# Expert loop of a mixture-of-experts layer: the turn of the gated rows moved into the next entry's up products, down products in one piece, two banks for the first tile's up products

## The chip, the cores and the metric

The kernel runs on one core of one Trainium2 chip. The metric is the device time of one launch in microseconds (us). Before the change it is 2559.64 us, the median of three runs (2558.33 to 2562.93).

## What is computed

One decoder layer over 1024 tokens of width 1024: three gated token mixers, then a mixture of 64 experts of which each token uses 8, and a shared expert. All arithmetic is in float32. The part that the change touches is the expert loop:

```python
def body(y, xs_b):
    rt, rw, e = xs_b                       # rows of tokens, their weights, the expert
    xb = h_pad[rt]
    hid = jax.nn.silu(xb @ w1[e]) * (xb @ w3[e])
    ob = (hid @ w2[e]) * rw[:, None]
    return y.at[rt].add(ob.astype(y.dtype)), None
```

w1[e] and w3[e] are 1024 x 256, w2[e] is 256 x 1024: 3 MB for each expert.

## The kernel before, in words

Each engine has its own program, written out by hand, and they meet at semaphores. The last third of the kernel, from about 1585 us on, is the expert loop. It runs over entries: one entry is one expert with up to 256 of its tokens, in a first tile of 128 and, for more than 128 tokens, a second tile. A tile of at most 64 tokens is "half": its products then use half of the array's columns, the up products in `up_half` and the down products in `down_half`. This run has 67 entries with 93 tiles, 63 full and 30 half.

For entry i the engines do this:

- SyncE (SP) loads the weights: `load_up` (w1 and w3, two transfers of 1 MB) into one of four buffers, `load_down` (w2, 1 MB) into one of two. Ahead of `load_down` for entry i-2 it waits for `e_O[0]`, the end of the down products of entry i-4, and ahead of `load_up` for entry i it waits for `e_hT[0]`, the turned rows of entry i-4.
- GpSimd (POOL) gathers the token rows (L779) four entries ahead, and adds the weighed results to the output with a scatter (L784).
- VectorE (DVE), in this order: `hidden_rows` of entry i (L2694, silu times the w3 half, reads the bank of the up products), `turn_rows` of entry i+2 (L2637), the list of tokens, `weigh` of entry i-1 (L2665, or L2669 and L2671 for a half tile), `take_list`.
- ScalarE (ACT): silu of entry i (L1931), then the copy of the turned rows from PSUM bank 1 into `hidT` (L1934).
- TensorE (PE), in `pe_item`: the up products of entry i (L1466, or L1471 for a half tile), 8 steps of k for each tile, into bank 4 for the first tile and bank 5 for the second; then `downs_begin` of entry i-1: the second tile's down products if there is one, and half of the first tile's (L1516, or L1522 for a half tile); then `turn_hidden` of entry i (two transposes for each tile, L1560, or one for a half tile, L1564), which waits for `e_hid`, the gated rows; then `downs_end` of entry i-1, the other half of the down products.

One product in float32 stands in the trace as two records, or as four for a half tile's k step: a full tile's up products are 16 records, a half tile's 32, and the first tile's down products are 8 records, 4 in each piece.

Before the change PE cannot start the up products of entry i+1 until the gated rows of entry i are there, since the transposes wait for them and stand ahead in its program. That also keeps bank 4 free of a clash: DVE has read it before PE writes it again.

Of the kernel before, what the change touches and what calls it, by code (L numbers as in the profile page):

```python
# [24 lines left out]
ALU = mybir.AluOpType  # L25
# [11 lines left out]
def layer_kernel(nc, a, out):  # L37
# [24 lines left out]
    with ctx:  # L62
# [202 lines left out]
        def bank_free(u):  # L265

            n = unit_count(u)
            if U_S <= u < U_C:
# [71 lines left out]
        e_T, e_red, e_idx, e_lists, e_sc = (sem("e_" + n) for n in ("T", "red", "idx", "lists", "sc"))  # L340
        to_clear = [*e_xg[0], *e_xg[1], *e_H, *e_si, *e_hid, *e_hT, *e_hc, *e_O, *e_ob,
                    e_T, e_red, e_idx, e_lists, e_sc, *e_w[2:], *e_v[2:]]
# [101 lines left out]
        def _(sp):  # L444
# [121 lines left out]
            with sp.Fori(1, NI // 4) as it:  # L566
                with sp.If(tokens(sp, 4 * it - 2) > 0):
                    for q in range(4):
                        i = 4 * it + q
                        with sp.If(tokens(sp, i) > 0):  # L570
                            sp.wait_ge(e_hT[0], i - 2)
                            load_up(expert_of(sp, i, NE - 1), q)
                        sp.nop()
                        with sp.If(tokens(sp, i - 2) > 0):
                            sp.wait_ge(e_O[0], i - 2)
                            load_down(expert_of(sp, i - 2, NE - 1), q % 2)
                        sp.nop()
                sp.nop()
# [345 lines left out]
        def _(pe):  # L924
# [526 lines left out]
            out_bank = (6, 2)  # L1451
# [13 lines left out]
            def up(j, h, r, k):  # L1465
                return t.matmul(bank(4 + j), xgT[r][:, k, P * j:P * (j + 1)], up_piece(h, r, k), start=(k == 0), stop=(k == KD - 1))  # L1466

            def up_half(j, b, k):
                w = w13[b][:, :, k, :].rearrange("p w (n f) -> p f w n", f=FK)
                for f in range(FK):  # L1470
                    mm = t.matmul(psum[HALF * f:HALF * (f + 1), 4 + j, :].rearrange("p (w n) -> p w n", w=2)[:, :, 0:P],  # L1471
                                  xgT[b % 2][:, k, P * j:P * j + HALF], w[:, f, :, :], start=(k == 0), stop=(k == KD - 1))
                return mm

            def up_half_first(b):
                for k in range(KD):
                    mm = up_half(0, b, k)
                mm.then_inc(e_H[0], 1)
# [6 lines left out]
            def up_first(n, h, r):  # L1485

                with pe.If(n > HALF):
                    for k in range(KD):
                        mm = up(0, h, r, k)
                    mm.then_inc(e_H[0], 1)  # L1490
                with pe.Else():
                    with pe.If(h > 0):
                        up_half_first(2 + r)
                    with pe.Else():
                        up_half_first(r)
                    pe.nop()
                pe.nop()
# [52 lines left out]

            def downs_end(n, p):
                with pe.If(n > HALF):
                    down(0, p, 1).then_inc(e_O[0], 1)
                with pe.Else():
                    down_half(0, p, 1).then_inc(e_O[0], 1)
                pe.nop()
# [31 lines left out]
            def pe_item(it, h, r):  # L1588
                i = pe.snap(4 * it + 2 * h + r)
                n = pe.snap(n_now)  # L1590
                before, now = pe.snap(i + 1), pe.snap(i + 2)
                with pe.If(n > 0):
# [8 lines left out]
                    up_first(n, h, r)  # L1601
# [10 lines left out]
                pe.nop()  # L1612
                with pe.If(pe.snap(n_last) > 0):
                    downs_end(pe.snap(n_last), 1 - r)
# [16 lines left out]
        def _(act):  # L1631
# [298 lines left out]
            def silu(j):  # L1930
                s.activation(sg[:, j, :], bank(4 + j)[:, 0:FF], ACT.Silu).then_inc(e_si[j], 1)  # L1931
# [10 lines left out]
            def act_item(it, q):  # L1942
# [38 lines left out]
        def _(dve):  # L1981
# [711 lines left out]
            def hidden(j):  # L2693
                v.tensor_tensor(hid[j], sg[:, j, :], bank(4 + j)[:, FF:2 * FF], ALU.mult).then_inc(e_hid[j], 1)  # L2694

            def hidden_rows(n, now):
                dve.wait_ge(e_si[0], now)
                hidden(0)
                with dve.If(n > P):
                    wide.up()  # L2700
                    wide.wait(e_si[1])
                    hidden(1)
# [41 lines left out]
            def dve_pair(it):  # L2744

                for p in range(2):
                    i = 2 * it + p
                    n = dve.snap(n_now)
                    with dve.If(n > 0):
                        hidden_rows(n, dve.snap(i + 2))  # L2750
# [50 lines left out]
```

## Time and profile before

| | |
|---|---|
| median of three runs | 2559.64 us |
| the profiled execution, first to last instruction | 2559.0 us |
| PE busy | 2430.9 us (95%) |
| DVE busy | 1184.1 us (46%) |
| POOL busy | 641.5 us (25%) |
| ACT busy | 483.6 us (19%) |
| mean granted TensorE clock | 0.984 of full |
| moved by DMA | 437.49 MB, mean 171 GB/s |
| chain that ended last, share on PE | 83% |

A busy time is the sum of an engine's instruction records; PE's records overlap a little, since matmuls are pipelined. The gap in which an engine did nothing stands in brackets behind an instruction in the timeline, with the instruction or transfer that ended it; "issue" is a gap in which the engine waited for nothing that the profile shows (its sequencer was still fetching, branching or loading registers), and "remote" is a release that the profile could not place.

### The profile page before, as it was taken

The numbers are of one execution on the slowest core, as the hardware profiler recorded it, in microseconds if no ns is written. First come the engines' busy times: TensorE is split into PE (matmuls) and PEld (weight loads), VectorE is DVE, ScalarE is ACT, GpSimd is POOL, SyncE is SP. The second block draws the span as 40 slices with busy tenths as digits, with TensorE's granted clock in tenths as the row PEclk, the third lists the DMA queues.
The fourth block names the chain that finished last, engine by engine and source line by source line (L and its number), as shares of the span: only waits on it lengthen the run. The fifth ranks groups of instructions, "written<-read, shape, count | busy, mean of one in ns | idle before, by whom it ended". The sixth has DMA issues, their size and how long they took to land.

```text
span 2559.0 us, 32436 instructions
## 1 busy us (share of the span) xinstructions
PE 2430.9 (95%) x8542; PEld 1183.9 (46%) x8543; DVE 1184.1 (46%) x2728; ACT 483.6 (19%) x892; POOL 641.5 (25%) x653
## 2 busy tenths in 40 slices
PE   6999999999999999999999999999998998998997
PEld 3444444555545565565444553344443443443443
DVE  3466232666645656763355764233333333333332
ACT  3311001444431233332111122000000000000000
POOL 0000000000021000001111535455445445534441
PEclk9999999999999999999999999999999999999999
DMA  8221335342362422223334125788799799989894
GB/s 258 64 52 41 77 84 147 103 136 95 114 163 70 99 59 74 78 95 119 108 111 127 67 89 196 241 288 257 240 315 311 236 307 356 335 263 355 307 298 100
DMA packets 122932, 437.49 MB, mean 171 GB/s; under 512 B 22204, under 2 KB 24460, under 8 KB 97120
## 3 DMA queue, kind: packets, MB, share of 16 engines
q1 hardware_dynamic: 78208, 306.91, 34.6%
q0 software_dynamic: 44640, 129.49, 19.6%
q8 instruction: 49, 0.80, 0.1%
q14 instruction: 35, 0.29, 0.0%
HBM read 369.72 MB, written 73.93 MB: 173 GB/s over the span
## 4 chain that ended last, share of the span: by engine, by line
PE 83%; DVE 7%; another core or an unknown queue 3%; issue 2%; DMA 2%; ACT 1%; SPq 1%; POOL 0%; ACTq 0%; DVEq 0%; POOLq 0%
PE psum L986 21%; PE psum L1466 17%; PE psum L1516 8%; PE psum L1071 8%; PE psum L1317 6%; PE psum L1334 3%; PE psum L1471 3%; PE psum L1274 2%; PE psum L1522 2%; PE psum L1378 2%; PE psum L1142 2%; PE psum L1152 2%; PE psum L1161 1%; PE psum L1401 1%
## 5 line engine op out<-in xcount | busy, mean ns | idle before, releaser
L986 PE MATMUL psum<-mem 128*128 128x512 f32 x1536 | 691.3, 595 | 1.3 <-DMA mem<-in_w_in 1.1
L1466 PE MATMUL psum<-mem 128*128 x1008 | 451.6, 604 | 7.5 <-issue 7.1
L779 POOL DMA_INDIRECT mem<-h_d,idx x312 | 317.5, 1018 | 395.3 <-DVE idx L2716 274.9
L986 PEld LDWEIGHTS psum<-mem 128*128 128x128 f32 x1536 | 279.8, 191 | 295.0 <-issue 291.7
L1466 PEld LDWEIGHTS psum<-mem 128*128 128x128 f32 x1008 | 193.8, 194 | 265.1 <-issue 264.9
L2694 DVE TENSOR_TENSOR mem<-mem,psum 128x256 f32<-128x256 f32 x93 | 39.1, 422 | 491.9 <-ACT mem L1931 448.2
L1516 PE MATMUL psum<-mem 128*128 128x512 f32 x504 | 245.9, 620 | 2.5 <-issue 1.3
L1071 PE MATMUL psum<-mem 128*128 128x512 f32 x448 | 192.8, 592 | 0.0
L784 POOL DMA_INDIRECT out_x<-mem,put x93 | 142.0, 1527 | 134.7 <-issue 86.9
L1931 ACT ACTIVATE mem<-psum 128x256 f32<-128x256 f32 x93 | 35.7, 385 | 720.3 <-PE psum L1466 371.6
L1317 PE MATMUL psum<-mem 128*128 128x512 f32 x384 | 165.0, 592 | 0.0
L1516 PEld LDWEIGHTS psum<-mem 128*128 128x128 f32 x504 | 91.8, 195 | 110.0 <-issue 109.6
L1071 PEld LDWEIGHTS psum<-mem 128*128 128x128 f32 x448 | 84.9, 190 | 105.7 <-issue 105.0
L1705 ACT ACTIVATE mem<-psum 128x512 f32<-128x512 f32 x96 | 57.1, 596 | 337.6 <-PE psum L986 334.6
L1471 PE MATMUL psum<-mem 128*64 128x256 f32 x960 | 116.5, 394 | 2.5 <-issue 2.4
L2665 DVE SCALAR_TENSOR_TENSOR mem<-psum,lst,mem 128x1024 f32<-128x1024 f32 x63 | 80.8, 1283 | 76.0 <-PE psum L1516 55.7
L1317 PEld LDWEIGHTS psum<-mem 128*128 128x128 f32 x384 | 72.9, 190 | 91.4 <-issue 91.4
L1334 PE MATMUL psum<-mem 128*128 128x512 f32 x256 | 112.3, 593 | 0.0
L2637 DVE STREAM_TRANSPOSE mem<-mem 128x1024 f32<-128x1024 f32 (+1 forms) x93 | 96.7, 1061 | 24.3 <-issue 21.1
L1471 PEld LDWEIGHTS psum<-mem 128*64 128x64 f32 x960 | 66.1, 136 | 63.5 <-issue 28.1
L743 POOL DMA_INDIRECT list_d<-mem x64 | 67.8, 1060 | 66.0 <-DVE mem L2509 48.9
L623 POOL DMA_DIRECT2D mem<-in_ada_w x16 | 14.3, 892 | 253.3 <-DVE mem L2032 243.4
(403 smaller groups left out, 2509.5 us busy)
## 6 DMA issues: line engine op xcount, KB each, us to landing
mem<-in_exp_w SPq DMA_DIRECT2D x201, 1024.0 KB
mem<-in_w_in SPq DMA_DIRECT2D x16, 2048.0 KB, 14.2
proj_d<-mem SPq DMA_DIRECT2D x104, 256.0 KB, 2.0
mem<-in_ada_w POOLq DMA_DIRECT2D x16, 1024.0 KB, 6.2
mem<-proj_d POOLq DMA_DIRECT2D x56, 256.0 KB, 2.9
mem<-proj_d POOLq DMA_DIRECT2D x20, 512.0 KB, 5.8
mem<-in_ada_w SPq DMA_DIRECT2D x4, 2048.0 KB, 23.0
mem<-in_w_branch SPq DMA_DIRECT2D x3, 2048.0 KB, 8.1
```

What stands on the lines that cost most here:

```text
L743: g.indirect_dma_start(list_d, bass.IndirectOffsetOnAxis(ap=dest[:, i, k:k + 1], axis=0), pay[:, i, k, :], None, bounds_check=P * NE * NT ...
L779: g.indirect_dma_start(x[:, 2 * P * n:2 * P * (n + 1)], None, h2_q, bass.IndirectOffsetOnAxis(ap=idx[:, p, j, n:n + 1], axis=0), bounds_ch ...
L784: return g.indirect_dma_start(y_out, bass.IndirectOffsetOnAxis(ap=i[0:n], axis=0), x[0:n], None, bounds_check=T - 1, oob_is_err=True, comp ...
L986: mm = t.matmul(bank(unit_bank(u)), l, r, start=(k == 0), stop=(k == KD - 1))
L1071: mm = t.matmul(bank(x), l[:, k, :], r[:, k, :], start=first and k == 0, stop=(k == 3), skip_group_check=not first)
L1317: mm = t.matmul(bank(n % 3), w[:, k, j * P:(j + 1) * P], yT[br][:, k, half * BW:(half + 1) * BW], start=(k == 0), stop=(k == 3))
L1334: mm = t.matmul(bank(half + 2 * (i == 1)), hT[:, k, i * P:(i + 1) * P], slot(("wo", half))[:, k, :], start=(k == 0), stop=(k == KD - 1))
L1466: return t.matmul(bank(4 + j), xgT[r][:, k, P * j:P * (j + 1)], up_piece(h, r, k), start=(k == 0), stop=(k == KD - 1))
L1471: mm = t.matmul(psum[HALF * f:HALF * (f + 1), 4 + j, :].rearrange("p (w n) -> p w n", w=2)[:, :, 0:P], xgT[b % 2][:, k, P * j:P * j + HALF ...
L1516: mm = t.matmul(bank(out_bank[j] + half), hidT[p][:, k, P * j:P * (j + 1)], w2[p][:, k, half * BW:(half + 1) * BW], start=(k == 0), stop=( ...
L2637: return v.transpose(xgT[p][:, :, P * j:P * j + 32 * groups].rearrange("p k (g b) -> p g k b", g=groups), xg[j][p][:, 0:2 * P * groups].re ...
L2665: v.scalar_tensor_tensor(out=ob[j][p], in0=banks(out_bank[j], 2), scalar=lst[:, p, j:j + 1], in1=g2b, op0=ALU.mult, op1=ALU.mult).then_inc ...
```

## The change

PE's `pe_item` gets another order. The up products of the first tile are cut after five of the eight k steps (`up_begin`, `up_end`). Between the two pieces PE now turns the gated rows of entry i-1, not those of entry i behind its own up products. The down products of entry i-1 then run in one piece (`downs`) behind all up products of entry i. After the last entry the loop's tail turns that entry's rows before its down products.

Since the up products of entry i+1 now start before DVE and ACT need have read those of entry i, the first tile's products alternate between banks 4 and 0 with the parity of the entry; the second tile's stay in bank 5. ACT counts a new semaphore `e_up` behind its silu, and SP's `load_up` waits for that in place of `e_hT[0]`.

```diff
-                            sp.wait_ge(e_hT[0], i - 2)
+                            sp.wait_ge(e_up, i - 3)
...
-            out_bank = (6, 2)
+            out_bank, up_banks = (6, 2), ((4, 0), (5, 5))
+            UP_AHEAD = 5
...
+            def up_begin(n, h, r):
+
+                with pe.If(n > HALF):
+                    for k in range(UP_AHEAD):
+                        up(0, h, r, k)
+                with pe.Else():
+                    with pe.If(h > 0):
+                        up_half_begin(2 + r)
+                    with pe.Else():
+                        up_half_begin(r)
+                    pe.nop()
+                pe.nop()
+
+            def up_end(n, h, r):
+
+                with pe.If(n > HALF):
+                    for k in range(UP_AHEAD, KD):
                         mm = up(0, h, r, k)
                     mm.then_inc(e_H[0], 1)
...
-            def downs_begin(n, p, loads, now):
+            def downs(n, p, loads, now):
...
                     down(0, p, 0)
+                    down(0, p, 1).then_inc(e_O[0], 1)
...
                         pe.wait_ge(e_w[r], 32 * (it + 1))
                         pe.sem_inc(e_go, 1)
                     pe.nop()
-                    up_first(n, h, r)
+                    up_begin(n, h, r)
+                pe.nop()
+                with pe.If(pe.snap(n_last) > 0):
+                    turn_hidden(pe.snap(n_last), before)
+                pe.nop()
+                with pe.If(n > 0):
+                    up_end(n, h, r)
                     with pe.If(n > P):
                         up_second(n, h, r)
                     pe.nop()
                     pe.reg_mov(n_now, tokens(pe, i + 1))
                 pe.nop()
                 with pe.If(pe.snap(n_last) > 0):
-                    downs_begin(pe.snap(n_last), 1 - r, 32 * it + 16 * h + 16 * r, before)
-                pe.nop()
-                with pe.If(n > 0):
-                    turn_hidden(n, now)
-                pe.nop()
-                with pe.If(pe.snap(n_last) > 0):
-                    downs_end(pe.snap(n_last), 1 - r)
+                    downs(pe.snap(n_last), 1 - r, 32 * it + 16 * h + 16 * r, before)
                 pe.nop()
                 pe.reg_mov(n_last, n)
...
             with pe.If(pe.snap(n_last) > 0):
-                downs_begin(pe.snap(n_last), 1, 16 * (NI // 2), NI + 1)
-                downs_end(pe.snap(n_last), 1)
+                turn_hidden(pe.snap(n_last), NI + 1)
+                downs(pe.snap(n_last), 1, 16 * (NI // 2), NI + 1)
...
-                silu(0)
+                silu(0, q % 2)
                 with act.If(n > P):
                     wide.up()
                     wide.wait(e_H[1])
-                    silu(1)
+                    silu(1, q % 2)
                 act.nop()
+                act.sem_inc(e_up, 1)
```

## Rows read from the trace of the kernel before

**Rows 1.** Groups by line, 1650 to 2559 us: busy, mean ns, idle before, releaser

```profile
L1522 PE MATMUL psum<-mem 128*64 128x512 f32 x232 | 63.9, 638 | 11.1 <-issue 6.2 <-DMA mem<-in_exp_w 3.0 <-DVE mem L2665 1.6
L1560 PE MATMUL psum<-ident,mem 128*128 128x128 f32 x118 | 22.3, 289 | 1.4 <-DVE mem L2694 1.3
L1564 PE MATMUL psum<-ident,mem 128*128 128x128 f32 x29 | 9.6, 331 | 43.4 <-DVE mem L2694 36.8 <-issue 6.5
```

**Rows 2.** Timeline of PE and ACT, entry of one full tile: start, us, gap

```profile
1884.73 7.03 PE L1466 MATMUL psum<-mem 128*128 x16
1891.60 1.88 PE L1516 MATMUL psum<-mem 128*128 128x512 f32 x4
1893.32 0.39 PE L1560 MATMUL psum<-ident,mem 128*128 128x128 f32 x2
1893.74 0.39 ACT L1934 ACTIVATE mem<-psum 128x256 f32<-128x256 f32 x1 [1.56 <-PE psum L1560]
```

**Rows 3.** Timeline, all engines, entry of one half tile with the longest stall

```profile
1972.58 1.98 PE L1516 MATMUL psum<-mem 128*128 128x512 f32 x4
...
1982.51 0.39 ACT L1931 ACTIVATE mem<-psum 128x256 f32<-128x256 f32 x1 [14.48 <-remote]
1983.40 0.47 PE L1564 MATMUL psum<-ident,mem 128*128 128x128 f32 x1 [8.84 <-DVE mem L2694]
1983.67 2.37 DVE L2637 STREAM_TRANSPOSE mem<-mem 128x1024 f32<-128x1024 f32 x2 [0.32 <-issue]
1983.81 3.77 PE L1516 MATMUL psum<-mem 128*128 128x512 f32 x4
...
1987.38 8.09 PE L1466 MATMUL psum<-mem 128*128 x16
...
1987.62 1.28 DVE L2665 SCALAR_TENSOR_TENSOR mem<-psum,lst,mem 128x1024 f32<-128x1024 f32 x1 [1.40 <-PE psum L1516]
```

**Rows 4.** Timeline of PE: the other waits of over 3 us at the turn

```profile
1612.40 0.70 PE L1560 MATMUL psum<-ident,mem 128*128 128x128 f32 x2 [5.39 <-DVE mem L2694]
...
1795.04 0.48 PE L1564 MATMUL psum<-ident,mem 128*128 128x128 f32 x1 [4.80 <-DVE mem L2694]
...
1916.53 0.47 PE L1564 MATMUL psum<-ident,mem 128*128 128x128 f32 x1 [4.21 <-DVE mem L2694]
...
2170.21 0.47 PE L1564 MATMUL psum<-ident,mem 128*128 128x128 f32 x1 [6.51 <-issue]
...
2364.01 0.48 PE L1564 MATMUL psum<-ident,mem 128*128 128x128 f32 x1 [5.70 <-DVE mem L2694]
2375.39 0.47 PE L1564 MATMUL psum<-ident,mem 128*128 128x128 f32 x1 [3.42 <-DVE mem L2694]
...
2479.24 0.48 PE L1564 MATMUL psum<-ident,mem 128*128 128x128 f32 x1 [5.60 <-DVE mem L2694]
```

**Rows 5.** Timeline of PE, a full entry whose predecessor is half

```profile
2143.48 1.08 PE L1522 MATMUL psum<-mem 128*64 128x512 f32 x4
2144.49 0.51 PE L1560 MATMUL psum<-ident,mem 128*128 128x128 f32 x2
2145.26 1.08 PE L1522 MATMUL psum<-mem 128*64 128x512 f32 x4 [0.27 <-issue]
2147.10 3.85 PE L1471 MATMUL psum<-mem 128*64 128x256 f32 x32 [0.76 <-issue]
```

**Rows 6.** Timeline of PE, a half second tile's down products in one piece

```profile
1879.10 1.94 PE L1522 MATMUL psum<-mem 128*64 128x512 f32 x8
```

**Rows 7.** Stretches: us, busy of PE PEld DVE ACT POOL, granted clock, DMA share, GB/s

```profile
1800.00:1900.00 100.00, 98.76 (x300) 44.10 (x299) 32.36 (x65) 7.04 (x20) 42.52 (x36) 1.00 0.83 260
...
2140.00:2175.00 35.00, 23.58 (x104) 9.77 (x103) 11.30 (x26) 2.09 (x6) 21.50 (x20) 0.89 1.03 381
2340.00:2380.00 40.00, 26.82 (x130) 11.21 (x127) 14.40 (x35) 1.99 (x6) 23.34 (x22) 0.85 1.03 377
```

**Rows 8.** What SP waited for in its queue, 1650 to 2559: total, times, longest

```profile
SPq L435 <- PE psum L1516: 301.0, 36, 15.5
```

More of the change, by code:

```diff
@@ L339, in layer_kernel @@
         e_v += [sem(f"e_v{b}") for b in (2, 3)]
-        e_T, e_red, e_idx, e_lists, e_sc = (sem("e_" + n) for n in ("T", "red", "idx", "lists", "sc"))
+        e_T, e_red, e_idx, e_lists, e_sc, e_up = (sem("e_" + n) for n in ("T", "red", "idx", "lists", "sc", "up"))
         to_clear = [*e_xg[0], *e_xg[1], *e_H, *e_si, *e_hid, *e_hT, *e_hc, *e_O, *e_ob,
-                    e_T, e_red, e_idx, e_lists, e_sc, *e_w[2:], *e_v[2:]]
+                    e_T, e_red, e_idx, e_lists, e_sc, e_up, *e_w[2:], *e_v[2:]]
         s_tform, TF0 = s_rs, 1
@@ L1465, in up @@
             def up(j, h, r, k):
-                return t.matmul(bank(4 + j), xgT[r][:, k, P * j:P * (j + 1)], up_piece(h, r, k), start=(k == 0), stop=(k == KD - 1))
+                return t.matmul(bank(up_banks[j][r]), xgT[r][:, k, P * j:P * (j + 1)], up_piece(h, r, k), start=(k == 0), stop=(k == KD - 1))
             def up_half(j, b, k):
@@ L1470, in up_half, with up_half_begin, up_half_end @@
                 for f in range(FK):
-                    mm = t.matmul(psum[HALF * f:HALF * (f + 1), 4 + j, :].rearrange("p (w n) -> p w n", w=2)[:, :, 0:P],
+                    mm = t.matmul(psum[HALF * f:HALF * (f + 1), up_banks[j][b % 2], :].rearrange("p (w n) -> p w n", w=2)[:, :, 0:P],
                                   xgT[b % 2][:, k, P * j:P * j + HALF], w[:, f, :, :], start=(k == 0), stop=(k == KD - 1))
                 return mm
-            def up_half_first(b):
-                for k in range(KD):
+            def up_half_begin(b):
+                for k in range(UP_AHEAD):
+                    up_half(0, b, k)
+            def up_half_end(b):
+                for k in range(UP_AHEAD, KD):
                     mm = up_half(0, b, k)
@@ L1483, in up_half_second @@
                 mm.then_inc(e_H[1], 1)
-            def up_first(n, h, r):
+            def up_begin(n, h, r):
                 with pe.If(n > HALF):
-                    for k in range(KD):
+                    for k in range(UP_AHEAD):
+                        up(0, h, r, k)
[8 more added lines that the diff above has]
+                with pe.If(n > HALF):
+                    for k in range(UP_AHEAD, KD):
                         mm = up(0, h, r, k)
@@ L1590, in pe_item @@
                 n = pe.snap(n_now)
-                before, now = pe.snap(i + 1), pe.snap(i + 2)
+                before = pe.snap(i + 1)
                 with pe.If(n > 0):
@@ L1928, in _, with silu @@
                     s.activation(tokens4[32 * i:32 * i + 32, g, :], column(32 * g, 32, 0), ACT.Copy)
-            def silu(j):
-                s.activation(sg[:, j, :], bank(4 + j)[:, 0:FF], ACT.Silu).then_inc(e_si[j], 1)
+            up_banks = ((4, 0), (5, 5))
+            def silu(j, p):
+                s.activation(sg[:, j, :], bank(up_banks[j][p])[:, 0:FF], ACT.Silu).then_inc(e_si[j], 1)
             def hidden_turned(j, p, n):
@@ L2691, in _, with hidden, hidden_rows @@
             dve.wait_ge(s_ys[1], 16 * (NT // 2))
-            def hidden(j):
-                v.tensor_tensor(hid[j], sg[:, j, :], bank(4 + j)[:, FF:2 * FF], ALU.mult).then_inc(e_hid[j], 1)
-            def hidden_rows(n, now):
+            up_banks = ((4, 0), (5, 5))
+            def hidden(j, p):
+                v.tensor_tensor(hid[j], sg[:, j, :], bank(up_banks[j][p])[:, FF:2 * FF], ALU.mult).then_inc(e_hid[j], 1)
+            def hidden_rows(n, now, p):
                 dve.wait_ge(e_si[0], now)
-                hidden(0)
+                hidden(0, p)
                 with dve.If(n > P):
@@ L2701, in hidden_rows @@
                     wide.wait(e_si[1])
-                    hidden(1)
+                    hidden(1, p)
                 dve.nop()
```

11 lines of the change are left out of this document (3 added, 8 removed).

## The prediction

> **What bounds the kernel now.** I read the loop's groups by line first. The up and down products themselves stand idle almost nowhere. PE's idle time sits ahead of the transposes: 43.4 us in front of the 29 transposes of half tiles and 1.4 us in front of the full ones, from 1650 us on [rows 1]. The timeline of a full entry shows why full entries don't suffer: 16 up records start at 1884.73, the down products at 1891.60, so 0.43 us a record; the transposes come at 1893.32, behind 1.7 us of down products, and the gated rows are there by then [rows 2]. The reader should compare the half entry: its transposes wait 8.84 us, since ACT's silu begins at 1982.51 only, although the up products had given way to down products at 1972.58. From silu to transposes it is then 0.9 us (1982.51 to 1983.40) [rows 3]. So the wait isn't work on ACT or DVE: the count of the finished up products reaches ACT up to about 10 us late, and the profile names no cause ("remote"). I call this the late count. Eight waits at a turn are over 3 us, 44.5 us together with the 8.84 [rows 3, 4]; with small ones the loop has 50.2 us of them (43.4 + 1.4 in the window, and the 5.39 ahead of it).
>
> Two costs hang on these waits. Behind a long one the four down records take 3.77 us in place of 1.88 and the next 16 up records 8.09 in place of 7.03 [rows 2, 3]: the granted clock has fallen to its lower level, 1.2 GHz (its mean is 0.85 to 0.89 over stretches with such waits, 1.00 over one without [rows 7]). That is about 2.9 us for each of eight. And where the previous entry is half, a piece of its down products covers only about 0.9 us: from 2143.48 to the next entry at 2147.10 it is 3.6 us [rows 5], while the same eight records in one piece take 1.94 us [rows 6].
>
> DMA isn't the bound over the whole loop (share 0.83 in a quiet stretch), but it is where half entries follow each other: 1.03 in both 2140 to 2175 and 2340 to 2380, at 377 to 381 GB/s [rows 7]. There PE even waits for weights, 3.0 us ahead of half down products [rows 1].
>
> **The turn, moved.** The transposes of entry i now stand behind all down products of entry i-1 and five eighths of the next entry's first tile. Added cover over before: four down records, 1.7 us full or 0.9 half (as 1.94 / 2 from rows 6), plus five k steps, 10 x 0.43 = 4.3 us full [rows 2] or 20 of 32 records of 3.85 us, 2.4 us half [rows 5]. So 6.0 us (full down, full next), 5.2 (half, full), 4.1 (full, half), 3.3 (half, half). Against the eight waits, with the neighbours that the timeline shows:
> - 5.39, 4.80, 5.60 (6.0 each): gone, 3.42 (5.2): gone, 4.21 (4.1): 0.1 left;
> - 8.84 (6.0): 2.8 left; 6.51 (5.2): 1.3 left; 5.70 (3.3): 2.4 left.
> Left 6.6 of 50.2, won about 44 us. That takes the late count to be as late as before.
>
> What is late next at those places is DVE. Down products of entry i wait for `e_ob`, the weighing of entry i-1, and DVE does that behind the gated rows and `turn_rows`: 2.37 + 1.28 us plus small steps, about 4 us from 1983.40 on [rows 3]. Before, 3.85 to 7 us of up products lay between. Now only three k steps do, 2.6 us full or 1.4 half. So each of the four late places loses a further 1.5 to 2 us: -6.
>
> **The clock.** Eight times 2.9 us is 23; where 1.3 to 2.8 us of wait remain some of it may too, so I take 17.
>
> **Down products in one piece.** Sixteen entries have a half predecessor whose four-record pieces stand on both sides of a turn. The pair of rows above gives 3.6 - 1.9 - 0.2 (transposes) = 1.5 us at one; others have a shorter gap at the end, and I take 1.0: +16.
>
> **Banks and semaphores.** The other bank for odd entries costs nothing; a product into bank 0 is the same instruction. DVE reads the bank that PE no longer writes. For SP, the wait ahead of `load_up` never shows: what SP waits for are the down products (301.0 us behind L1516 [rows 8]), since `load_down` stands ahead of the next `load_up` in its queue. So neither the earlier `e_up` nor the later transposes move a load; with everything behind it, SP gets going as soon as down products end, as before. ACT's added count is one register-free step behind a silu, in front of a wait: nothing. ACT's copy of the turned rows is now due within three k steps. It starts 0.42 us after the transposes and takes 0.39 (1893.32 to 1894.13) [rows 2], 0.8 of 2.6 us, or of 1.4 where the entry is half: covered, with 0.6 us to spare in the worst case.
>
> **Branches.** PE's sequencer now branches between the two pieces of the up products. No row shows that path. Its price lies between nothing, where queued matmuls cover it, and the whole of an entry's end path: there 0.9 us of half down products don't cover it and leave 0.76 us, so about 1.6 us [rows 5]. Full pieces (4.3 and 2.6 us) cover it. The last three k steps of a half tile (1.4 us) nearly do. For 16 half-first entries I take 0.4 us each, -6; the ends are 0 and 26. The tail of the loop loses some 1 us, as the last entry's turn and copy stand alone.
>
> **DMA.** In the two saturated stretches lie three of the waits (6.51, 5.70, 3.42; 11.9 us won by the list above), their clock (8.7 less what remains) and some pieces, about 25 us of the gain. PE can't run ahead of the weights there for long. Loads already in flight give some room: I take off 9, the ends being 0 and 20.
>
> **Sum.** 44 - 6 + 17 + 16 - 6 - 1 - 9 = 55 us. From the profiled execution's 2559.0, which lies 0.6 us under the median, that is 2504.0; I forecast 2504.5 us for the median.
>
> A rule of the Trainium skill speaks against the DMA term. Its page "DMA: Bandwidth & Descriptors", section "Issuing engines are not separate DMA queues", says that transfers of SP and GpSimd run on the same 16 engines and interleave. By it, gathers and scatters that a faster PE asks for sooner would push the weights back, and the whole 25 us of the two stretches would be lost: 2495 (the sum without the DMA term) + 25, near 2520. The rows agree so far that the share is 1.03 there; they don't show how much room the buffers give.
>
> **Rivals.**
> - *DMA takes over*: weights and gathers set the pace in all stretches with half entries, and only isolated waits (5.39, 4.80, 5.60 and 6.0 of the 8.84, 22 us, and 11 of clock) are won, less 6 for branches: 27 us, about 2532. For: share 1.03. Against: 0.83 elsewhere.
> - *The late count follows PE*: if the count is held by PE's own queue until PE runs dry, the longer run only makes the count later, the wait stays as long, and just the one-piece gain is left, 16 - 7: 2550. For: the waits end without a cause in the profile. Against: a lateness tied to a busy DMA fits the places (the two stretches, 75 us of some 950, hold three of the eight).
> - *The branches and the copy decide (slower)*: one mechanism. PE's sequencer waits for ACT's copy before it issues the down products; if branch path plus copy exceed the 2.6 us of the three k steps, each entry pays. It decides from 2.6 us; the known parts are 0.8 + 1.6 = 2.4. At 1 us over in all 67 entries that is 67 us against 55: about 2571.
> - *The clock hovers*: by the skill's page "TensorE: Matmul & The Clock Gate", section "A second HAM failure mode: psum-queue depth-cycling", short idle gaps between groups that cycle through banks can make the clock swing. As a mechanism here: 16 half-first entries at the lower level would add 3.85 us each, 62 us, and the result would be about 2566. Gaps of 0.3 to 0.8 us stand in the trace now, and the clock stays at 1.00 from 1800 to 1900 [rows 7].
> - *It changes nothing*, gains and new waits cancel: within 5 us.
>
> **Chances.** Forecast (2480 to 2524) 0.66; DMA takes over (to 2545) 0.15; late count follows PE 0.07; nothing 0.04; branches 0.06; clock 0.02. Faster by over 0.2% (5.1 us, what a measurement of this kernel can tell from no change) is forecast, DMA and nearly all of the late count: 0.87; within 0.2%: 0.05; slower: 0.08. The range 2475 to 2540 holds the forecast's cases and most of the DMA case. Its low end is a sum with full branches' cover and no DMA loss (2504 - 15, and another 14 for gaps too small to have a term), its high end the sum with their far ends (2504 + 26 - 6 + 20 - 9, which is 2535) and a little more.
>
> **What would show it.** Right: waits ahead of L1560 and L1564 (under their new lines) of 15 us or less in all, late silus still there ("remote"), fewer lower-clock stretches, entries of full tiles still 10.5 us. DMA rival: new waits for the weights ahead of products. Late-count rival: silus that start only when PE is idle, and waits at the turn as long as now. Branch rival: "issue" gaps ahead of the last k steps or the down products in most entries. My forecast is wrong above all if the lateness of the count grows with how far PE runs, or if the saturated stretches are wider than the two.

## The result, and the profile after

The changed kernel takes 2547.7 us (median of 4 runs, 2541.6 to 2551.3), the kernel before beside it 2561.0 (4 runs, 2558.3 to 2562.9). The ratio is 0.9943, 95% interval 0.9925 to 0.9962: faster by some 15 us (9.7 to 19.2), where 55 were forecast and the range ended at 2540. The profiled execution has a span of 2539.9 us, against 2559.0.

The groups of PE by line, changed kernel, 1650 to 2540 us (busy, mean ns, idle before, releaser). L1467 and L1472 are the up products, full and half, L1534 and L1540 the down products, L1573 and L1577 the transposes:

```profile
L1467 PE MATMUL psum<-mem 128*128 x927 | 414.0, 594 | 0.2 <-issue 0.2
L1534 PE MATMUL psum<-mem 128*128 128x512 f32 x480 | 223.4, 614 | 22.1 <-ACT mem L1949 9.8 <-issue 7.8 <-DMA mem<-in_exp_w 3.0
L1472 PE MATMUL psum<-mem 128*64 128x256 f32 x928 | 116.4, 395 | 1.4 <-issue 1.4
L1540 PE MATMUL psum<-mem 128*64 128x512 f32 x232 | 66.3, 679 | 32.2 <-ACT mem L1949 27.1 <-DVE mem L2681 2.6 <-DMA mem<-in_exp_w 1.8
L1573 PE MATMUL psum<-ident,mem 128*128 128x128 f32 x118 | 22.4, 289 | 0.0
L1577 PE MATMUL psum<-ident,mem 128*128 128x128 f32 x29 | 8.2, 282 | 2.0 <-DVE mem L2712 2.0
```

The same view of the kernel before, 1650 to 2559 us, for its up products and its full down products:

```profile
L1466 PE MATMUL psum<-mem 128*128 x934 | 416.9, 602 | 5.6 <-issue 5.2
L1516 PE MATMUL psum<-mem 128*128 128x512 f32 x480 | 232.4, 617 | 1.9 <-DMA mem<-in_exp_w 0.9 <-issue 0.7
L1471 PE MATMUL psum<-mem 128*64 128x256 f32 x928 | 112.7, 394 | 2.5 <-issue 2.4
```

The waits at the turn are gone: 2.0 us where 44.8 stood [rows 1]. They have moved one step down the line. PE now waits 54.3 us ahead of the down products (22.1 + 32.2, before 1.9 and the 11.1 of rows 1), and the profile has 36.9 of these end with ACT's copy of the turned rows, L1949. One more belongs to the copy, though the profile calls it "issue". PE's down products follow the copy by 0.54 us there:

```profile
2459.32 0.38 ACT L1949 ACTIVATE mem<-psum 128x256 f32<-128x256 f32 x1 [13.59 <-remote]
2460.24 1.22 PE L1534 MATMUL psum<-mem 128*128 128x512 f32 x1 [5.92 <-issue]
```

So PE waits 42.8 us for the copy. The timeline shows one such place in the changed kernel, first PE (start, us, gap before and its releaser):

```profile
1978.69 4.45 PE L1467 MATMUL psum<-mem 128*128 x10
1982.98 0.27 PE L1577 MATMUL psum<-ident,mem 128*128 128x128 f32 x1
1983.09 2.74 PE L1467 MATMUL psum<-mem 128*128 x6
1993.00 3.68 PE L1540 MATMUL psum<-mem 128*64 128x512 f32 x8 [7.16 <-ACT mem L1949]
```

ACT in the same stretch, its copy and then its silu:

```profile
1992.31 0.28 ACT L1949 ACTIVATE mem<-psum 128x128 f32<-128x128 f32 x1 [17.12 <-remote]
1993.14 0.38 ACT L1946 ACTIVATE mem<-psum 128x256 f32<-128x256 f32 x1 [0.56 <-issue]
```

And GpSimd (POOL), which issues the gathers (L779) and scatters (L784):

```profile
1971.99 1.03 POOL L779 DMA_INDIRECT mem<-h_d,idx  x1 [4.00 <-DVE idx L2734]
1973.32 1.01 POOL L779 DMA_INDIRECT mem<-h_d,idx  x1 [0.30 <-issue]
...
1988.77 1.00 POOL L779 DMA_INDIRECT mem<-h_d,idx  x1 [0.30 <-issue]
1990.08 1.00 POOL L779 DMA_INDIRECT mem<-h_d,idx  x1 [0.30 <-issue]
1994.38 1.49 POOL L784 DMA_INDIRECT out_x<-mem,put  x1 [3.30 <-issue]
```

Read the three together. The five-eighths of up products, the transposes and the rest run without a gap; the eight down records behind them are in one piece, as the change wants. The transpose ends at 1983.25, but ACT's copy of its output begins at 1992.31, 9 us later, and its releaser is "remote", the same sign as for the late silus of before [rows 3]. A count here is the semaphore update that a group of PE's products gives at its end. PE has long run out of work by then. So the count doesn't wait for PE's queue to run dry: it runs dry at 1985.8 and the count takes 6.5 us more. What ends 1.2 us ahead of the copy is GpSimd's unbroken row of indirect transfers, from 1971.99 to 1991.08, with 0.3 us between one and the next. The waits of ACT over the whole execution (total, times, longest) show whose counts are late now:

```profile
ACT mem L1949 <- remote: 164.8, 12, 17.1
...
ACT mem L1946 <- remote: 76.1, 15, 9.8
```

Before, these "remote" waits all stood at the silu (L1931, 15 of them, 175.6 us) and none at the copy. Over 1590 to 2470 us the mean granted clock is 0.97 in both kernels, the DMA share 0.89 against 0.87.

The trace also keeps the moment of most semaphore updates (223 to 268 of some 268 counts of PE in each run). Each update from 1640 us on is set here against the group of the same semaphore that ended last before it, and against GpSimd's rows (transfers with under 0.6 us between them). Late sums are of counts over 1 us late; the last column is the time that rows run on beyond their first 9 us.

```
kernel                       late counts, sum   of the transposes   longest row   rows beyond 9 us
before                            20,  86 us        0,  0 us          21.8 us        81 us
the change                        39, 171          13, 64             21.8           91
one step ahead (e1)               36, 152           4, 22             21.7           93
two steps ahead (e5)              34, 147           4, 30             21.7           93
before, pause (e8)                17,  49           1,  3             14.6           34
the change, pause (e9)            38, 121          12, 34             15.9           36
one step, pause (e6)              33, 104           5, 15             13.9           23
two steps, pause (e10)            24,  71           2,  4             13.9           26
one step, long pause (e12)         0,   0           0,  0              6.3            0
gathers paced (e3)                 0,   0           0,  0              6.3            0
```

In the kernel before, 24 of 26 counts that came over 0.3 us late fell inside such a row, in the change 42 of 44. All 11 and all 19 counts given 9 us or more into a row were late; of those given in a row's first 1.5 us, 0 of 40 and 1 of 43 were. Most come about when the row ends: of the counts over 1 us late that fell in a row, 15 of 20 and 32 of 38 arrived within 1.6 us of its end, the others mostly earlier.

### The profile page after: what moved, and what is told of

Its sections match the earlier page's. It is cut to its first block, busy times and chain, and to the rows that moved or that the text cites. A ratio compares the mean times of both kernels' runs of the same rounds, so it can differ in the third digit from the quotient of the medians.

```text
span 2539.9 us, 32531 instructions
## 1 busy us (share of the span) xinstructions
PE 2417.7 (95%) x8542; PEld 1180.5 (46%) x8543; DVE 1183.5 (47%) x2728; ACT 482.9 (19%) x892; POOL 641.6 (25%) x653
## 4 chain that ended last, share of the span: by engine, by line
PE 83%; DVE 7%; another core or an unknown queue 5%; issue 2%; DMA 2%; ACT 1%; SPq 1%; POOL 0%; ACTq 0%; DVEq 0%; POOLq 0%
PE psum L986 21%; PE psum L1467 16%; PE psum L1534 8%; PE psum L1071 8%; PE psum L1317 6%; PE psum L1472 3%; PE psum L1334 3%; PE psum L1274 2%; PE psum L1540 2%; PE psum L1378 2%; PE psum L1142 2%; PE psum L1152 2%; PE psum L1161 1%; DMA mem<-in_ada_w 1%
## 5 line engine op out<-in xcount | busy, mean ns | idle before, releaser
L1467 PE MATMUL psum<-mem 128*128 x1008 | 450.2, 594 | 2.0 <-DVE mem L2653 1.2
L779 POOL DMA_INDIRECT mem<-h_d,idx x312 | 317.5, 1018 | 396.6 <-DVE idx L2734 277.3
L1467 PEld LDWEIGHTS psum<-mem 128*128 128x128 f32 x1008 | 187.0, 191 | 230.1 <-issue 230.1
L1534 PE MATMUL psum<-mem 128*128 128x512 f32 x504 | 237.8, 619 | 26.4 <-issue 12.2
L784 POOL DMA_INDIRECT out_x<-mem,put x93 | 142.1, 1528 | 117.2 <-issue 71.7
L1534 PEld LDWEIGHTS psum<-mem 128*128 128x128 f32 x504 | 96.7, 197 | 159.4 <-issue 159.4
L1949 ACT ACTIVATE mem<-psum 128x256 f32<-128x256 f32 (+1 forms) x93 | 29.7, 348 | 590.0 <-PE psum L1573 221.0
L1472 PE MATMUL psum<-mem 128*64 128x256 f32 x960 | 121.4, 395 | 6.1 <-issue 6.1
L2653 DVE STREAM_TRANSPOSE mem<-mem 128x1024 f32<-128x1024 f32 (+1 forms) x93 | 96.7, 1061 | 27.6 <-issue 20.4
L2681 DVE SCALAR_TENSOR_TENSOR mem<-psum,lst,mem 128x1024 f32<-128x1024 f32 x63 | 80.7, 1283 | 61.9 <-PE psum L1534 49.2
L1540 PE MATMUL psum<-mem 128*64 128x512 f32 x240 | 68.2, 677 | 32.2 <-ACT mem L1949 27.1
L1472 PEld LDWEIGHTS psum<-mem 128*64 128x64 f32 x960 | 65.2, 135 | 64.0 <-issue 29.6
```

Source lines behind the costliest of these rows:

```text
L779: g.indirect_dma_start(x[:, 2 * P * n:2 * P * (n + 1)], None, h2_q, bass.IndirectOffsetOnAxis(ap=idx[:, p, j, n:n + 1], axis=0), bounds_ch ...
L784: return g.indirect_dma_start(y_out, bass.IndirectOffsetOnAxis(ap=i[0:n], axis=0), x[0:n], None, bounds_check=T - 1, oob_is_err=True, comp ...
L1467: return t.matmul(bank(up_banks[j][r]), xgT[r][:, k, P * j:P * (j + 1)], up_piece(h, r, k), start=(k == 0), stop=(k == KD - 1))
L1472: mm = t.matmul(psum[HALF * f:HALF * (f + 1), up_banks[j][b % 2], :].rearrange("p (w n) -> p w n", w=2)[:, :, 0:P], xgT[b % 2][:, k, P * j ...
L1534: mm = t.matmul(bank(out_bank[j] + half), hidT[p][:, k, P * j:P * (j + 1)], w2[p][:, k, half * BW:(half + 1) * BW], start=(k == 0), stop=( ...
L1540: mm = t.matmul(psum[HALF * half:HALF * (half + 1), out_bank[j] + half, :], hidT[p][:, k, P * j:P * j + HALF], w2[p][:, k, half * BW:(half ...
```

## Experiments

**How far ahead the turn stands.** One step in place of five, and then two:

```diff
-            UP_AHEAD = 5
+            UP_AHEAD = 1
```

> The changed kernel with the cut behind one k step in place of five. The changed kernel waited 54 us ahead of its down products, mostly for ACT's copy of the turned rows, whose go (the count of the transposes) came up to 9 us late. Theory P: PE's counts are late when they fall more than some 3 to 4 us into an unbroken row of GpSimd's indirect transfers, whatever they count. With the cut behind one step the transposes end about 3 us earlier behind the previous up products, mostly ahead of such a row, and seven k steps (6.0 us full, 3.4 half) stand between them and the down products: waits ahead of the down products under 15 us. Waits at the turn come back, those of before less about 2.2 us each (full) or 1.1 (half): about 30 us. Result 2530 to 2540. Rival D (the late counts belong to saturated transfers of weights and hit any count alike): waits only change their place, 2543 to 2552. Rival B (branches and copy): issue gaps stay, 2545.

> The changed kernel with the cut behind two k steps. With one step it took 2528, with five 2548. Theory P (a PE count is late when it falls into GpSimd's unbroken row of transfers beyond its third or fourth): the transposes' count goes out 0.43 us later (full) than with one step, still within the first 1.5 us of GpSimd's row, and the turn has 0.43 us more cover: 2524 to 2534, waits at the turn a little under the 13.5 us that one step left. Rival: the optimum lies at the very start and each step costs (2548 - 2528) / 4 = 5 us: 2533.

One step: 2528.1 us (4 runs), ratio 0.9868 (0.9853 to 0.9882). Two steps: 2517.5 us (5 runs), ratio 0.9842 (0.9829 to 0.9856). Groups of PE by line with one step, 1650 to 2559 us:

```profile
L1540 PE MATMUL psum<-mem 128*64 128x512 f32 x232 | 60.1, 634 | 16.9 <-issue 13.5 <-DMA mem<-in_exp_w 1.9 <-DVE mem L2681 1.5
L1573 PE MATMUL psum<-ident,mem 128*128 128x128 f32 x118 | 22.8, 293 | 2.9 <-DVE mem L2712 2.9
L1577 PE MATMUL psum<-ident,mem 128*128 128x128 f32 x29 | 8.7, 298 | 10.6 <-DVE mem L2712 6.9 <-issue 3.7
```

One step came out a little under its expected 2530 to 2540, two steps well under 2524 to 2534. Less cover ahead of the turn is better here. The turn waits again (13.5 us), but one wait for ACT's copy is left where the change has 42.8 us of them. The profile calls this one "issue" too:

```profile
1968.20 6.17 PE L1467 MATMUL psum<-mem 128*128 x14
1979.31 0.28 ACT L1949 ACTIVATE mem<-psum 128x128 f32<-128x128 f32 x1 [12.61 <-remote]
1980.00 3.68 PE L1540 MATMUL psum<-mem 128*64 128x512 f32 x8 [5.63 <-issue]
```

The count of these transposes came 10.9 us late, more than seven k steps (6.0 us) can cover. With two steps the waits for the copy are 15.1 us (9.7 by the profile and 5.5 that it calls "issue") and the turn's are 6.7. So the place of the turn, not the turn inside the up products, cost the change 19 to 26 us (by the ratios). Of the 89 groups of transposes in the trace, 3 end more than 3 us into one of GpSimd's rows in the kernel before, 49 in the change, and 23 with one step and with two. The silus still wait as before: with one step 172.8 us of "remote", 20 times.

**Down products in one piece, alone.** The kernel before, both pieces ahead of the turn:

```diff
...
-                    downs_begin(pe.snap(n_last), 1 - r, 32 * it + 16 * h + 16 * r, before)
+                    downs(pe.snap(n_last), 1 - r, 32 * it + 16 * h + 16 * r, before)
...
                 with pe.If(n > 0):
                     turn_hidden(n, now)
...
-                with pe.If(pe.snap(n_last) > 0):
-                    downs_end(pe.snap(n_last), 1 - r)
```

> The kernel before with one part of the change alone: the down products of the previous entry run in one piece ahead of the turn; the turn stays behind the entry's own up products, one bank, the old semaphore. Both theories: the turn has 3.4 us (full) or 1.9 us (half) of cover in place of 1.7 and 0.9, so eight long waits lose about 1.7 or 0.9 each (50 to about 38 us), and the 16 entries with a half predecessor win about 1 us each: 2530 to 2540. If the pieces cost nothing, as my term of 16 us would then be wrong, 2548 to 2555.

Measured: 2550.0 us (6 runs), ratio 0.9951 (0.9936 to 0.9966), 8.7 to 16.4 us faster, where 2530 to 2540 was expected. This small edit gets nearly all that the whole change gets. Idle time ahead of the half down products is 5.9 us in place of 11.1, at the half turn 20.4 in place of 43.4; new is 14.3 us ahead of the full up products, 11.3 of it "issue". It holds two gains, the one piece and the piece more of cover, which this run can't part. Part of what it wins goes again to late counts: 34 are over 1 us late (156 us) where 20 were, 10 of them of down products and 4 of transposes (3 and 0 before).

**Is it the weights' traffic?** Of the loads of w1 and w3 inside the loop only k steps 0 to 3 are sent; the other half isn't loaded, and the products use what the buffers hold:

```diff
-                            load_up(expert_of(sp, i, NE - 1), q)
+                            load_up(expert_of(sp, i, NE - 1), q, KD // 2)
```

> The changed kernel, with half of each load of w1 and w3 in the loop left out (k steps 0 to 3 are loaded, the products read older values for the rest), so 1 MB less of 3 MB for each entry; GpSimd does what it did. Rival D: the DMA share falls from 0.9 to about 0.65, late counts vanish, waits ahead of the down products under 8 us, 2500. Theory P: late counts of over 1 us are still there, at least half as many as now, wherever GpSimd's rows are over 4 us long; waits of 20 to 50 us; 2520 to 2545.

Measured: 2541.0 us (2 runs), ratio 0.9917 (0.9896 to 0.9937), an interval that overlaps the change's. DMA moved 225 GB/s at a share of 0.77 (297 at 0.89 with all loads). The down products' waits for the copy are nearly as long, 32.4 us where 36.9 stood:

```profile
L1534 PE MATMUL psum<-mem 128*128 128x512 f32 x480 | 223.4, 614 | 17.3 <-ACT mem L1949 10.8 <-issue 4.2 <-DVE mem L2681 1.3
...
L1540 PE MATMUL psum<-mem 128*64 128x512 f32 x232 | 62.2, 646 | 27.1 <-ACT mem L1949 21.6 <-issue 3.0 <-DVE mem L2681 1.5
```

The 4.8 us of waits for weights are gone, and the counts are as late (48 over 1 us late, 221 us). A full DMA isn't what delays them. By the medians the weights' traffic held the change back by about 7 us; with only two runs here, the two intervals allow from nothing to 17.

**Rows broken by waiting.** GpSimd waits for each pair of gathers to land before it sends the next:

```diff
+            def fetch_pair(j, p, groups):
+                gather(xg[j][p], j, p, groups, e_xg[j][p])
+                sent[j][p].up()
+                sent[j][p].wait(e_xg[j][p])
...
```

> The changed kernel, with GpSimd waiting for each pair of gathers to land before it issues the next, so that no more than two or three indirect transfers stand in an unbroken row. Theory P: PE's counts come on time, waits ahead of transposes and down products under 10 us in place of 56; as GpSimd waits some 1.5 to 2 us for each of 156 pairs (about 300 us beside its 580 in the loop) it may come near being a bound itself. 2500 to 2530. Rival D: late counts stay as frequent as they are (some 25 of over 1 us), and the slower gathers add waits: 2547 to 2570.

Measured: 2950.0 us (4 runs), ratio 1.1514, where 2500 to 2530 was expected. The pacing costs far more than it can win: where 1.5 to 2 us of waiting for a pair was assumed, the row below shows 7.99 us, and PE waits 278.9 us in the window for the weighing, which waits for gathers. But of 268 counts of TensorE none was over 0.3 us late. Groups of PE (here L1542 and L1548 are the down products, full and half), 1650 to 2559 us, and behind them GpSimd's timeline:

```profile
L1542 PE MATMUL psum<-mem 128*128 128x512 f32 x361 | 202.6, 718 | 135.6 <-DVE mem L2689 97.5 <-DVE mem L2695 38.1
...
L1548 PE MATMUL psum<-mem 128*64 128x512 f32 x136 | 52.5, 915 | 143.3 <-DVE mem L2689 125.0 <-DVE mem L2695 18.3
```

```profile
1978.92 1.07 POOL L779 DMA_INDIRECT mem<-h_d,idx  x1 [0.31 <-issue]
1980.29 1.05 POOL L779 DMA_INDIRECT mem<-h_d,idx  x1 [0.30 <-issue]
1989.34 1.00 POOL L779 DMA_INDIRECT mem<-h_d,idx  x1 [7.99 <-DMA mem<-h_d,idx]
```

**Rows broken by a pause.** No wait, but an empty loop of three turns on GpSimd's sequencer behind each pair of gathers; with one step ahead, and in the kernel before:

```diff
+            def pause():
+                with pool.Fori(0, 3) as _:
+                    pool.nop()
             def fetch_tile(n, j, p):
                 gather(xg[j][p], j, p, (0, 1), e_xg[j][p])
+                pause()
                 with pool.If(n > P * j + HALF):
                     gather(xg[j][p], j, p, (2, 3), e_xg[j][p])
+                    pause()
```

> The changed kernel with the cut behind one k step, and GpSimd's sequencer counting an empty loop of three turns (some 1 us) behind each pair of gathers, so that its rows of indirect transfers are broken without a wait for a landing. If the length of the unbroken row holds PE's counts: late counts of over 1 us fall from 38 to under 10 and the waits at turn, copy and down products from 32 us to under 12: 2508 to 2520. If it is the backlog of GpSimd's transfers and not the row of its instructions: late counts as before (30 to 40), 2526 to 2535.

> The kernel before with the same empty loop on GpSimd behind each pair of gathers. If the unbroken row is the cause: waits at the turn fall from 50 us to under 20 with no change on PE at all, and with the clock's share 2520 to 2540. If not: 2555 to 2568.

One step with the pause: 2497.9 us (5 runs), ratio 0.9775 (0.9762 to 0.9788), against 0.9868 without it. Kernel before with the pause: 2539.5 us (7 runs), 0.9940 (0.9923 to 0.9957). The pause shows up less than it was meant to, since the engine still works off most pairs at 0.3 us; "some 1 us" was too high (sixteen turns leave about 2.2 us between two pairs in e12, so three turns are some 0.4 us, an estimate from that). What it breaks are the long rows (longest 13.9 and 14.6 us in place of 21.8). PE's idle time in the window falls from 40.9 to 22.0 us with one step. But the mechanism came out only in part. With one step, 33 counts are still over 1 us late where fewer than 10 were expected, with a sum of 104 us for 152, and the waits at turn, copy and down products are 18.9 us where under 12 were. In the kernel before with the pause, the waits at the turn are 28.5 us, not under 20. Of the 18.9 us that PE waits less with one step, 12.0 had stood as "issue" ahead of the half down products (13.5 us, now 1.5), and 5.6 of these followed a late copy.

**The change itself, with the pause.** Five steps, nothing else:

> The change as it is (five steps ahead of the turn) with the empty loop of three turns on GpSimd's sequencer behind each pair of gathers. Theory (the price of the change is counts of TensorE that arrive late while GpSimd issues an unbroken row of transfers, and the loop shortens the rows): the waits of the down products for ScalarE's copy of the turned rows, 37 us in the change (9.8 at the full, 27.1 at the half down products), shrink to about 10 us, and the median falls from 2548 to about 2520. Rival (the loop helped at one step only, by its timing there): the waits for the copy stay over 25 us and the median within 8 us of 2548.

Measured: 2506.5 us (4 runs), ratio 0.9792 (0.9772 to 0.9812), where about 2520 was expected. PE by line, 1650 to 2500 us (with the pause, L1540 and L1546 are the down products, full and half):

```profile
L1540 PE MATMUL psum<-mem 128*128 128x512 f32 x476 | 222.5, 616 | 17.7 <-issue 10.9 <-ACT mem L1955 6.8
...
L1546 PE MATMUL psum<-mem 128*64 128x512 f32 x232 | 58.7, 629 | 16.1 <-DMA mem<-in_exp_w 6.2 <-ACT mem L1955 5.8 <-issue 2.7
```

GpSimd's timeline at the head of the loop, where the changed kernel has one row from 1600.41 to 1622.91:

```profile
1610.32 0.99 POOL L779 DMA_INDIRECT mem<-h_d,idx  x1 [0.30 <-issue]
1611.62 1.00 POOL L779 DMA_INDIRECT mem<-h_d,idx  x1 [0.31 <-issue]
1615.82 1.00 POOL L779 DMA_INDIRECT mem<-h_d,idx  x1 [3.20 <-issue]
1617.12 1.00 POOL L779 DMA_INDIRECT mem<-h_d,idx  x1 [0.30 <-issue]
```

The waits for the copy (now L1955) fall from 36.9 us to 12.6 by the profile, and from 42.8 to 16.9 with the one in each trace that it calls "issue" (here 4.27 us at 1902.65, 0.58 us behind a copy). The lower clock holds for 27.3 us in place of 58.0, and half of that difference, 15 us, is what it costs PE. The 25.9 and the 15 us are a little more than the 35.3 us between the two spans. The entry that stalled for 7.16 us in the change has its copy at 1966.02, behind a transpose of 1964.23, as GpSimd's row ended at 1964.46, and its down products follow with 0.20 us of gap. This is the run that carries the explanation: the order of PE's work is the change's, and only GpSimd's rows differ. The number of late counts hardly moves (39 and 38); they are less late (171 and 121 us, those of the transposes 64 and 34).

**Two steps, and SyncE's old wait, with the pause; a longer pause.** Behind `e_up` the loads of w1 and w3 may start at the silu; the old wait (with five steps and no pause, then with one step and the pause) was

```diff
-                            sp.wait_ge(e_up, i - 3)
+                            sp.wait_ge(e_hT[0], i - 2)
```

> The changed kernel (cut behind five k steps) with one part undone: SP's load of w1 and w3 waits for the turned rows again, as before, in place of the count behind silu. The turned rows of an entry now come 3 to 5 us into the next entry, so each load of 2 MB starts up to 5 us later than in the changed kernel. My prediction said that this wait never shows, with the loads 9 us and more ahead: 2543 to 2552, no difference. If the loads' time counts, DMA waits in the stretches with half entries grow by 3 to 5 us each: 2552 to 2565.

> One step ahead of the turn, the empty loop, and SyncE's wait ahead of the loads of w1 and w3 on the count of the transposes again, as before. Theory (the earlier start of the 2 MB of loads, which the change's e_up brings, costs by itself, 19 us in the change with five steps): 2480, range 2475 to 2490. Rival (it cost only where the late counts were many, with five steps): within 5 us of 2498.

> Two steps ahead of the turn, with the empty loop of three turns behind each pair of gathers. Theory (the loop's and the step count's gains are of one kind, late counts, but with two steps the turn's own stall for VectorE's gated rows goes too: 2528 to 2518 without the loop): 2490, range 2485 to 2500. Rival (with short rows the second step only puts the transposes' count later): 2500 to 2510.

> One step ahead of the turn, with an empty loop of sixteen turns, not three, behind each pair of gathers. Theory (late counts go with the length of GpSimd's rows): gaps of a microsecond or more between its pairs of transfers, under 10 counts over 1 us late where three turns had 38, and the median 2485 to 2500, if GpSimd has the time to spare. Rival (the three turns helped by something other than the counts): late counts fall and the time doesn't, 2500 or more; with GpSimd late, waits of VectorE for gathered rows and of TensorE for VectorE show instead, and the median is over 2520.

Old wait in the change: 2528.7 us (4 runs), ratio 0.9896 (0.9872 to 0.9919), which neither of its two expectations allowed (2543 to 2552, or slower). It is 12 us under the change by the ratios, 19 by the medians. With one step and the pause: 2495.4 us (4 runs), 0.9761 (0.9735 to 0.9786), an interval that holds the 0.9775 without it. So the earlier loads cost time in the change, and none that can be measured with one step and shorter rows; which of the two takes it away is not shown. What SyncE waited for in its queue, 1650 to 2540 us, in the change with the old wait:

```profile
SPq L435 <- PE psum L1534: 266.8, 40, 14.4
SPq L435 <- remote: 62.5, 15, 7.2
SPq L435 <- PE psum L1573: 57.9, 28, 4.0
SPq L435 <- PE psum L1540: 52.3, 13, 9.3
SPq L435 <- PE psum L1577: 19.7, 10, 2.8
```

and in the change itself:

```profile
SPq L435 <- PE psum L1534: 330.0, 38, 17.1
SPq L435 <- PE psum L1540: 77.2, 15, 11.7
SPq L435 <- remote: 18.3, 3, 8.7
```

Two steps with the pause: 2492.7 us (4 runs), ratio 0.9738 (0.9721 to 0.9756), the fastest of all, 66 us under the kernel before and 50 or so under the change, and inside its expected range. Sixteen turns in place of three (one step): 2626.0 us (4 runs), ratio 1.0261. There no count is over 1 us late (of 244), no row is over 6.3 us, and GpSimd is late with its gathers, so that down products wait for the weighing (PE by line, 1650 to 2500 us):

```profile
L1540 PE MATMUL psum<-mem 128*128 128x512 f32 x424 | 210.1, 647 | 42.6 <-DVE mem L2687 15.5 <-DVE mem L2693 14.1 <-issue 13.0
...
L1546 PE MATMUL psum<-mem 128*64 128x512 f32 x192 | 60.3, 760 | 63.6 <-DVE mem L2687 34.9 <-DVE mem L2693 28.0 <-issue 0.6
```

DMA's share is 0.83 in this run, above the 0.77 of the run with half of the loads, where 48 counts were late. Both ways of breaking every row remove the late counts and lose more than that in gathers. Neither is a fix; the short pause is a compromise between the two costs.

## Why the prediction was wrong

By its own terms, in its order:

- *The turn, 44 of 50.2 us won, with the late count "as late as before"*: for the up products' count this held. Before, 17 of their 77 counts followed were over 1 us late (75 us), after, 22 of 79 (94 us), and only 2.0 us of wait are left at the turn (6.6 had been forecast).
- **The step that failed** is the one on ACT's copy: "covered, with 0.6 us to spare in the worst case". Its price, 0.8 us, was read from a clean entry [rows 2]. I had found that TensorE's counts may come up to 10 us late, and gave the lateness to one count only. The copy waits for a count of TensorE too, that of the transposes. Before, it was never late (0 of 83 over 1 us): the turn itself started when a late count came, at the end of GpSimd's row. All eight long waits at the turn end 0.4 to 1.9 us behind the end of a row, and so the transposes' own count fell outside one. Take the turn's wait away and the transposes fall into the row that they used to outlast (49 of 89 more than 3 us into one, 3 before). 13 of 84 were late, 64 us, and 42.8 us stood on PE's path behind a cover of three k steps, where the forecast had nothing. That cancels the 43 us won at the turn. The change with the pause (2506.5 us) supports it: with the rows shorter, the waits for the copy are 16.9 us. It isn't quite the forecast come true, though, since the pause helps the kernel before as well (0.9940): between these two the change is worth 0.9792 / 0.9940 = 0.985, 38 us.
- *DVE next, -6*: 1.4 and 2.6 us of waits for the weighing (L2681); too dear by 2.
- *The clock, +17*: hardly anything. The mean granted clock of 1590 to 2470 us is 0.97 in both kernels, and the trace's clock records give 64.9 us of the loop at half the clock before and 58.0 after, worth about 3.5 us. The lower clock followed the stalls to their new place: the eight down records at 1993.00 take 3.68 us, not 1.94 [rows 6]. With the pause it is 27.3 us.
- *Down products in one piece, +16*: e2 gives 8.7 to 16.4 us with a piece more of cover in it, so 16 is its upper end and the one piece alone is not measured. In the entry that the forecast read [rows 5] the transposes take 0.5 us and not 0.2, so 1.2 us were to be won there and not 1.5. In the change all half ones do stand in one piece.
- *Branches, -6*: near the zero end. "issue" ahead of up products is 0.2 + 1.4 us in the window, 7.6 before.
- *Banks and semaphores*: "neither the earlier `e_up` nor the later transposes move a load" is wrong. It was read from a kernel in which the transposes are done early. In the new order the old wait would bind, 57.9 + 19.7 us of SyncE's time, and `e_up` takes it away. The loads start sooner and the kernel is slower by 12 to 19 us for it. Why, is not settled: the restored wait leaves the late counts' number (39) and shortens their sum (157 for 171 us) and the waits for the copy (24.2 for 36.9 by the profile), so it may be no more than another phase against GpSimd's rows.
- *DMA, -9*: about 7 by e4's median, and not pinned down better. The Trainium skill's page "DMA: Bandwidth & Descriptors" (section "Issuing engines are not separate DMA queues") says that transfers started by SyncE and by GpSimd run on the same 16 DMA engines and interleave. The forecast's own price for that was 25 us; in the change waits for weights are 4.8 us, so no run bears that price out. In e10, at a mean share of 0.92, they are 11.9 us and the largest of PE's waits: there this limit begins to show.

Idle and busy time of PE add up: by the six groups idle fell from 65.9 to 57.9 us and busy time from 857.8 to 850.7, together 15 us of the 19.1 between the spans.

Of the rivals, "the late count follows PE" came nearest in its time (2550) and was wrong in its mechanism, since counts stayed out 6.5 us after PE had run dry. Its words against a weak point did apply: my forecast would be wrong "if the lateness of the count grows with how far PE runs". It doesn't grow; more counts are met by it.

Open: why a count of TensorE is held while GpSimd issues indirect transfers. The runs show that it goes with GpSimd's rows and not with the load on DMA (e3, e4, e12). From the change to e9 rows get shorter while GpSimd is as busy (434.4 and 441.1 us of 1590 to 2470), and the counts are less late. In e3 and e12, where no count is late, GpSimd also issues more slowly (300.3 and 386.0 us), so how much of that is the length of a row is not shown. The runs don't show the path; nor why the second half of a long row stops PE's own sequencer too (below).

## What to carry to other kernels

A delay of no named cause is a property of something shared until shown otherwise: price it at every handover that the new order has, above all at those whose input used to be released by the late event itself. Move a producer earlier only as far as its consumer's cover allows: here two of eight steps ahead and six behind beat five and three by some 26 us. A gap that the profile calls "issue" isn't always the sequencer's own, as at 2460.24 in the change and at 1980.00 with one step: compare its end with the end of what the engine needed. And look at what another engine was issuing when a "remote" wait ends, before the waiting engine's own order is changed.

## What the runs showed of the hardware

Counts of TensorE arrive late while GpSimd issues indirect transfers back to back (1.0 us each, 0.3 us between): by up to 10.0 us in the change and 12.4 in e4. None is over 1 us late in 268 and in 244 where no row is over 6.3 us (e3, e12). PE's issue suffers as well. In the changed kernel, with GpSimd's row running from 1600.41 to 1622.91:

```profile
1609.96 3.61 PE L1472 MATMUL psum<-mem 128*64 128x256 f32 x29
1614.10 0.39 PE L1472 MATMUL psum<-mem 128*64 128x256 f32 x1 [0.54 <-issue]
1616.92 0.39 PE L1472 MATMUL psum<-mem 128*64 128x256 f32 x1 [2.43 <-issue]
1619.05 0.59 PE L1472 MATMUL psum<-mem 128*64 128x256 f32 x1 [1.74 <-issue]
1621.23 1.01 PE L1534 MATMUL psum<-mem 128*128 128x512 f32 x1 [1.60 <-issue]
1623.37 1.01 PE L1534 MATMUL psum<-mem 128*128 128x512 f32 x1 [1.13 <-issue]
```

PE stands in the middle of a group of up products, waits for nothing that the profile shows, and goes on as the row ends. With the pause (e9) these gaps are gone at this place; elsewhere gaps of 1.4 to 3.2 us with no releaser remain. A pause of three empty turns on a sequencer, behind every second transfer, was worth 53 us of 2558 together with the change; each of the two alone gave 15 (the change, and e8).
